# Moving the output-projection products and the router's normalisation steps of a two-block model kernel

## What was changed

The early products of `w_out` for the second token half are ordered anew: chunk 0 and 1 stay among the last steps of the recurrence, in other portions; chunk 2 goes behind the transpose of the late blocks, chunk 3 behind the router's bias (`shift_sum`). `route(0)` goes ahead of `turn_x(1, 0)`. On ScalarE the copy of the first half's partial logits goes ahead of a transpose's copy, and the scaling of the second half's x goes between the two exponentials. On VectorE the product of gain and scale goes behind both sums into x, and the four normalisation operations of the first half's h2, so far all between the two halves' logits, are spread: one between them, one behind them, one after the shares, one after the choice. The three semaphore increments that open the experts go behind the copy of `pgT`.

```diff
--- before.py
+++ after.py
@@ -542,9 +542,9 @@
         RECUR = {(1, 5): [("so", 0, 0, 0)],
                  (2, 2): [("so", 0, 1, 1), ("ws", 1, 0, 1)], (2, 3): [("so", 1, 0, 1), ("ws", 1, 1, 0)], (2, 4): [("so", 1, 1, 0)],
                  (3, 1): [("ws", 2, 0, 2)], (3, 2): [("so", 2, 0, 2)],
-                 "end": [("open", 0, EARLY[:2]), ("ws", 2, 1, 3), ("ws", 3, 0, 3), ("open", 0, EARLY[2:]),
-                         ("so", 2, 1, 3), ("so", 3, 0, 3), ("open", 1, EARLY[:2]), ("ws", 3, 1, 2), ("open", 1, EARLY[2:]),
-                         ("so", 3, 1, 2), ("open", 2, EARLY), ("open", 3, EARLY[:3])]}
+                 "end": [("ws", 2, 1, 3), ("ws", 3, 0, 3), ("open", 0, EARLY[:2]), ("so", 2, 1, 3), ("so", 3, 0, 3),
+                         ("open", 0, EARLY[2:]), ("ws", 3, 1, 2), ("open", 1, EARLY[:4]), ("so", 3, 1, 2),
+                         ("open", 1, EARLY[4:])]}
         MIX_AT = {(3, 4): (0, 0), (3, 5): (0, 1), (3, 6): (0, 2)}
         FIRST_VALUES = {(1, 4): (0, 0), (2, 1): (1, 1)}
         MODS_ROWS = [(0, 16, 24), (0, 24, 48), (1, 16, 48)]
@@ -1892,7 +1892,7 @@
 
             pe.wait_ge(mix_ready, 3)
             mix_turn(1)
-            open_mix(3, EARLY[3:])
+            open_mix(2, EARLY)
             pe.wait_ge(*banks.read_out(("mixT", 1)))
             def shift_router():
                 o = banks.new("rt_shift")
@@ -1940,12 +1940,13 @@
             close_mix(0)
             close_mix(1)
             shift_sum()
+            open_mix(3, EARLY)
             for g in range(2):
                 turn_x(0, g)
             close_mix(2)
             close_mix(3)
+            route(0)
             turn_x(1, 0)
-            route(0)
             route_sum(0)
             turn_x(1, 1)
             route(1)
@@ -2362,8 +2363,8 @@
             for g in range(2):
                 copy_turned(0, g)
             half_squares(1, 0)
+            copy_out(("rt_part", 0), rt_part[:, 0, :], lambda o: o[:, 0:P])
             copy_turned(1, 0)
-            copy_out(("rt_part", 0), rt_part[:, 0, :], lambda o: o[:, 0:P])
             half_squares(1, 1)
             act.sem_inc(squares_ready, 1)
             copy_turned(1, 1)
@@ -2373,10 +2374,11 @@
                 act.activation(rt[:, t, :], rt[:, t, :], ACT.Exp, bias=rstat[:, 4 + t:5 + t], accum_out=rstat[:, 6 + t:7 + t]).then_inc(act_step, 1)
                 act.wait_ge(act_step, act_steps())
                 act.sem_inc(rt_exp, 1)
-            act.wait_ge(rstd_ready, 4)
-            for g in range(2):
-                cs = slice(512 * g, 512 * g + 512)
-                act.activation(h2[:, 1, cs], x[:, 1, cs], ACT.Copy, scale=rstat[:, 3:4]).then_inc(x_normed, 1)
+                if t == 0:
+                    act.wait_ge(rstd_ready, 4)
+                    for g in range(2):
+                        cs = slice(512 * g, 512 * g + 512)
+                        act.activation(h2[:, 1, cs], x[:, 1, cs], ACT.Copy, scale=rstat[:, 3:4]).then_inc(x_normed, 1)
             act.activation(rstat[:, 31:32], half, ACT.Silu).then_inc(act_step, 1)
             act.wait_ge(act_step, act_steps())
 
@@ -3049,36 +3051,23 @@
             V.tensor_tensor(w_rt, w_rt, gain_fm.unsqueeze(2).to_broadcast([P, KT, 32]), ALU.mult).then_inc(dve_step, 1)
             dve.wait_ge(dve_step, dve_steps())
             dve.sem_inc(wrt_scaled, 1)
-            add_mix(1, 0)
-            dve.sem_inc(x1_ready, 1)
-            dve.wait_ge(rows_loaded[0], 32)
-            dve.wait_ge(gain_loaded, 16)
-            V.scalar_tensor_tensor(rows[:, 1, :], rows[:, 1, :], 1.0, gain, ALU.add, ALU.mult).then_inc(dve_step, 1)
-            dve.wait_ge(dve_step, dve_steps())
-            dve.sem_inc(gain_scaled, 1)
-            add_mix(1, 1)
-            dve.sem_inc(x1_ready, 1)
+            for g in range(2):
+                add_mix(1, g)
+                dve.sem_inc(x1_ready, 1)
             dve.wait_ge(*banks.full("rt_bias"))
             V.tensor_copy(rt_bias[:, 0:E1], banks.tile("rt_bias")[:, 0:E1]).then_inc(banks.when_read("rt_bias"), 1)
             dve.wait_ge(*banks.read_out("rt_bias"))
             work, a0, tmp, pos, gat = (aff[0:E1, i, :] for i in range(5))
             V.memset(a0, 1.0).then_inc(dve_step, 1)
             dve.wait_ge(dve_step, dve_steps())
-            def shares_of(t):
-                dve.wait_ge(rt_exp, t + 1)
-                V.reciprocal(rstat[:, 8 + t:9 + t], rstat[:, 6 + t:7 + t]).then_inc(dve_step, 1)
-                dve.wait_ge(dve_step, dve_steps())
-                V.tensor_scalar(rt[:, t, :], rt[:, t, :], rstat[:, 8 + t:9 + t], None, ALU.mult).then_inc(dve_step, 1)
-                dve.wait_ge(dve_step, dve_steps())
-                dve.sem_inc(aff_ready, 1)
-
             for t in range(NT):
                 if t:
-                    for g in range(2):
-                        before_norm(0, g)
-                    shares_of(0)
-                    for g in range(2):
-                        norm2(0, g)
+                    dve.wait_ge(rows_loaded[0], 32)
+                    dve.wait_ge(gain_loaded, 16)
+                    V.scalar_tensor_tensor(rows[:, 1, :], rows[:, 1, :], 1.0, gain, ALU.add, ALU.mult).then_inc(dve_step, 1)
+                    dve.wait_ge(dve_step, dve_steps())
+                    dve.sem_inc(gain_scaled, 1)
+                    before_norm(0, 0)
                 dve.wait_ge(*banks.full(("rt", t)))
                 dve.wait_ge(rstd_ready, 3 + t)
                 V.scalar_tensor_tensor(rt[:, t, :], banks.tile(("rt", t))[:, 0:E1], rstat[:, 2 + t:3 + t], rt_bias[:, 0:E1],
@@ -3087,7 +3076,15 @@
                 V.tensor_reduce(rstat[:, 4 + t:5 + t], rt[:, t, :], AX.X, ALU.max, negate=True).then_inc(dve_step, 1)
                 dve.wait_ge(dve_step, dve_steps())
                 dve.sem_inc(rt_max, 1)
-            shares_of(1)
+            before_norm(0, 1)
+            for t in range(NT):
+                dve.wait_ge(rt_exp, t + 1)
+                V.reciprocal(rstat[:, 8 + t:9 + t], rstat[:, 6 + t:7 + t]).then_inc(dve_step, 1)
+                dve.wait_ge(dve_step, dve_steps())
+                V.tensor_scalar(rt[:, t, :], rt[:, t, :], rstat[:, 8 + t:9 + t], None, ALU.mult).then_inc(dve_step, 1)
+                dve.wait_ge(dve_step, dve_steps())
+                dve.sem_inc(aff_ready, 1)
+            norm2(0, 0)
             dve.wait_ge(*banks.full("affT"))
             o = banks.tile("affT")[0:E1, 0:S]
             for r in range(CAP1 // 8):
@@ -3106,14 +3103,15 @@
             V.tensor_tensor(gat, o, tmp, ALU.mult).then_inc(banks.when_read("affT"), 1)
             dve.wait_ge(*banks.read_out("affT"))
             dve.sem_inc(choice_ready, 1)
+            norm2(0, 1)
+            dve.wait_ge(*banks.full("pgT"))
+            o = banks.tile("pgT")
+            V.tensor_copy(pg_tm, o[:, 0:64].rearrange("p (i t e) -> p i t e", i=2, t=NT)).then_inc(banks.when_read("pgT"), 1)
+            dve.wait_ge(*banks.read_out("pgT"))
             dve.wait_ge(gate1_loaded[0], 48)
             dve.sem_inc(m_hid, 1)
             dve.sem_inc(m_acc, 1)
             dve.sem_inc(m_y, 1)
-            dve.wait_ge(*banks.full("pgT"))
-            o = banks.tile("pgT")
-            V.tensor_copy(pg_tm, o[:, 0:64].rearrange("p (i t e) -> p i t e", i=2, t=NT)).then_inc(banks.when_read("pgT"), 1)
-            dve.wait_ge(*banks.read_out("pgT"))
             with dve.Fori(0, E1) as e:
                 moe1_vector(dve, e)
 
```

## What the kernel has to compute

```python
def rmsnorm(x, g):
    xf = x.astype(F32)
    y = xf * lax.rsqrt(jnp.mean(xf * xf, axis=-1, keepdims=True) + RMS_EPS)
    return (y * g.astype(F32)).astype(x.dtype)

def modulate(h, shift, scale):
    return h * (1 + scale) + shift
```

## Baseline

| what | us |
|---|---|
| median of 3 runs (lowest, highest) | 2141.23 (2139.07, 2144.1) |
| the profiled execution, its own time | 2139.07 |
| span of the profiled execution | 2137.2 |
| PE busy | 1705.2 (80%) |
| VectorE (DVE) busy | 615.9 (29%) |
| ScalarE (ACT) busy | 282.5 (13%) |
| share of the chain: PE, DMA (ring<-in_w_moe alone) | 48%, 46% (45%) |
| `mix_ready` 3 on VectorE, end of its last product (L3026) | 388.3 |
| `close_mix(3)` ends on PE | 399.58 |
| first weight matmul of expert 0 (L618) starts | 419.47 |
| DVE L3056 (gain), ACT L2379 (two scalings together) | 1.23, 1.34 |

### Profiler output for the unedited kernel

The page is one execution under the profiler, slowest core; times in us unless marked ns, Lnnn a source line. Parts: engine busy times, 40 slices in busy tenths (PEclk is TensorE's granted clock), DMA queues, the critical chain, the costliest instruction groups (busy, mean ns, idle before and its releaser), DMA issues.

```text
span 2137.2 us, 27858 instructions
## 1 busy us (share of the span) xinstructions
PE 1705.2 (80%) x11289; PEld 883.4 (41%) x11289; DVE 615.9 (29%) x1280; ACT 282.5 (13%) x592; POOL 100.2 (5%) x137
## 2 busy tenths in 40 slices
PE   6999999865566656666555665999999899999997
PEld 3677777611111111111111111888888433333333
DVE  4755664500000000000000002566613422222222
ACT  3213331200000000000000001113420100000001
POOL 1012221100000000000000001000200000000000
PEclk9999999998888787787888787999999999999999
DMA  9623028799999999999999998466357799999996
GB/s 401 259 79 140 3 98 334 274 423 431 431 432 431 432 432 432 431 430 428 433 433 431 431 432 355 161 233 261 104 192 290 281 422 429 429 428 428 429 427 292
DMA packets 53046, 728.95 MB, mean 341 GB/s; under 512 B 5924, under 2 KB 6372, under 8 KB 10596
## 3 DMA queue, kind: packets, MB, share of 16 engines
q1 hardware_dynamic: 50832, 720.66, 80.6%
q10 hardware_dynamic: 2132, 7.14, 0.9%
HBM read 726.69 MB, written 1.08 MB: 341 GB/s over the span
## 4 chain that ended last, share of the span: by engine, by line
PE 48%; DMA 46%; DVE 3%; issue 1%; ACT 1%; POOL 0%; SPq 0%; DVEq 0%; ACTq 0%; POOLq 0%
DMA ring<-in_w_moe 45%; PE psum L1077 7%; PE psum L912 7%; PE psum L618 4%; PE psum L944 3%; PE psum L1506 2%; PE psum L1515 2%; PE psum L636 2%; PE psum L1229 2%; PE psum L1380 2%; PE psum L923 1%; PE psum L1241 1%; PE psum L1255 1%; PE psum L1794 1%; PE psum L1395 1%
## 5 line engine op out<-in xcount | busy, mean ns | idle before, releaser
L618 PE MATMUL psum<-ring,main 128*32 128x512 f32 x2016 | 324.6, 803 | 198.0 <-DMA ring<-in_w_moe 192.5
L618 PEld LDWEIGHTS psum<-ring,main 128*32 128x32 f32 x2016 | 75.0, 141 | 437.6 <-DMA ring<-in_w_moe 240.2
L912 PE MATMUL psum<-ring,main 128*64 128x512 f32 x1008 | 227.5, 598 | 14.9 <-DMA ring<-in_w_moe 14.1
L636 PE MATMUL psum<-ring,main 128*32 128x512 f32 x1000 | 144.1, 721 | 80.6 <-DMA ring<-in_w_moe 80.6
L678 DVE TENSOR_TENSOR main<-main,psum 128x512 f32<-128x512 f32 x16 | 11.0, 688 | 564.2 <-ACT main L699 564.2
L1077 PE MATMUL psum<-main,ring 128*128 128x256 f32 x768 | 167.6, 379 | 0.0
L1077 PEld LDWEIGHTS psum<-main,ring 128*128 128x128 f32 x768 | 145.4, 190 | 19.9 <-issue 0.5
L912 PEld LDWEIGHTS psum<-ring,main 128*64 128x64 f32 x1008 | 73.8, 137 | 163.6 <-issue 126.2
L944 PE MATMUL psum<-ring,main 128*64 128x512 f32 x480 | 106.3, 595 | 0.9 <-ACT main L1045 0.9
L636 PEld LDWEIGHTS psum<-ring,main 128*32 128x32 f32 x1000 | 32.8, 124 | 175.8 <-DMA ring<-in_w_moe 110.1
L2119 ACT ACTIVATE main<-psum 128x512 f32<-128x512 f32 (+5 forms) x115 | 53.2, 485 | 226.3 <-PE psum L1077 61.8
(11 more groups left out here) (513 smaller groups left out, 2014.8 us busy)
## 6 DMA issues: line engine op xcount, KB each, us to landing
ring<-in_w_moe SPq DMA_DIRECT2D x70, 4096.0 KB, 23.7
ring<-in_w_moe SPq DMA_DIRECT2D x135, 2048.0 KB, 22.3
ring<-in_w_in SPq DMA_DIRECT2D x36, 1024.0 KB, 5.0
ring<-in_w_mod SPq DMA_DIRECT2D x28, 1024.0 KB, 8.2
main<-in_w_mod SPq DMA_DIRECT2D x20, 1024.0 KB, 8.1
ring<-in_w_moe SPq DMA_DIRECT2D x13, 1024.0 KB, 13.5
main<-in_w_moe SPq DMA_DIRECT2D x13, 1024.0 KB, 17.1
ring<-in_w_out SPq DMA_DIRECT2D x8, 1024.0 KB, 6.0
```

Source lines behind the costliest of these rows:

```text
L618: last = mm(psum[32 * j:32 * j + 32, b, :], xg1[:, k, :], w[:, 512 * j:512 * j + 512], start=k == 0, stop=k == KT - 1)
L636: last = mm(psum[q:q + 32, BANK_Y, :], hidT[:, P * (f % 4) + 32 * (f // 4):P * (f % 4) + 32 * (f // 4) + 32], w[:, r, 512 * g:512 * g + 51 ...
L912: last = nc.tensor.matmul(psum[CAP2 * u:CAP2 * u + CAP2, b, :], xg2[:, 4 * h + k, CAP2 * u:CAP2 * u + CAP2], w[u][:, k, :], start=h == 0 a ...
```

## Timing with the edit

Change in run time: +0.65%.

The changed kernel takes 2153.95 us (median; 2149.68 to 2160.37), the kernel before 2141.23: a ratio of 1.0065, 95% interval 1.005 to 1.0081, so it is slower by 12.7 us. That lies above the forecast range, and it is three times the forecast loss of 4.4 us. The profiled execution has a span of 2149.9 us against 2137.2. PE in the lines is TensorE, DVE VectorE, ACT ScalarE, POOL GpSimd; `...` marks lines left out.

A forecast was written before the change was run, and what follows sets the result against it. Transfers were taken to set the time once the experts run. The choice 3.3 us later plus 0.4 us made 3.7 us at the first expert matmul, 2141.2 becoming about 2145; with a clock risk, forecast 2145.6 us, 8 in 10 within 2141.0 to 2150.0.

The forecast's parts named there:

- What carries a delay to the end: First expert matmul, at 419.47 us: a later start reaches the end nearly one to one; an earlier one up to some 2.5 us.
- Reordering the recurrence gives about 0.3 us: Last steps of the recurrence, ahead of mix_ready: the new order of early products was to gain about 0.3 us.
- The products moved behind `mix_ready`: 9 of 21 block products go behind mix_ready: 1.4 plus 2.8 us, last close_mix from 399.58 to about 403.4 us.
- the side risk: TensorE idle about 3 us before mix_ready: a granted clock of 0.50 would add 2 to 4 us, chance a third.
- The sign on which the risk was built: Profile of the kernel before: an idle of 3.01 us at 404.8 us went with a granted clock of 0.50.
- The router part: Between the two logits: about 2.2 us of waiting freed, against gain product 1.23, one L3031 and ScalarE's scalings 1.34 us.
- 0.4 us more: Behind the choice: 0.4 us more for the normalisation operation ahead of the pgT copy, giving 3.7 us at the first expert matmul.
- The hole in the weight stream: Before expert 0 frees slots: the prefetch has run dry by 420 us, DMA share 0.54 at 175 GB/s.

## Review

### Why the prediction was wrong

The forecast had the direction right (slower) and was wrong in size: 4.4 us were forecast and 12.7 measured. The main cause of the measured outcome is that the first matmul of expert 0, which opens the steady weight stream, starts 13.5 us later (432.95 us instead of 419.47), with the loss spread over three parts; the largest, 6.0 us, is TensorE at 1.2 GHz instead of 2.4 for some 13 us at the end of the recurrence. For that start the forecast had a gain of 0.3 us in the recurrence, a loss of 4.2 from the moved products and a gain of some 0.2 in the router, 3.7 in all; measured, from a common mark ahead of them, are losses of 6.0, 4.9 and 2.7, 13.6 in all.

1. **What carries a delay to the end: right.** The prediction said that a later first expert matmul reaches the end nearly one to one, since the prefetch has run dry by then. It came 13.5 us later and the span grew by 12.7. From the first to the last matmul of that kind it took 0.9 us more (880.7 and 879.8 us), and from there to the end 1.7 us less.

2. **"Reordering the recurrence gives about 0.3 us": the step that failed.** It was reckoned with the durations of a full clock, and the clock was put down as a risk only behind the idle ahead of `mix_ready`. In the changed kernel the clock fell at about 372 us, amid the recurrence, and stayed at half until 385; the part from the last step ahead of the recurrence's end to the transpose of its output took 25.8 us instead of 19.8. The groups of instructions between 371.5 and 385.2 us took 13.7 us; the same groups took about 7.3 in the kernel before, an estimate from their starts there. So the clock cost 6.3 us, and what is left of the part's 6.0 us is the forecast gain of 0.3. With that reordering alone the kernel was 5.5 us slower (2146.08 against 2140.54), with the same fall of the clock. With the old order kept and other parts of the change made, the same part took 19.8 us at full clock, or 21.3 with a short fall. The early products of `w_out` looked like mere filling of waits. They were also the dense work (128x256) among small products of 64x64 and 128x64, and with fewer of them there the clock fell for longer. Putting matmuls whose output nobody reads into the changed kernel bears this out in steps, with one profiled execution each: two of them, in the idle of 0.70 us, delayed the fall by some 4 us and cut it to 10; ten, in three places, cut it to 3 us and the part to 22.2 us, at a total of 2147.18 us although TensorE did more. The busy share in the profile does not show the difference. The kernel before and the one with the router part alone have the same order of TensorE's work there and were busy for 4.89 and 5.00 of 5 us in the same two windows; the clock was 1.00 and 1.00 in the one, 0.90 and 0.76 in the other. What exactly makes the clock fall stays open; the old order stands near the edge too.

3. **The products moved behind `mix_ready`: right in kind, with the clock as the side risk that came true.** Expected were 4.2 us of added matmuls for the last close of the accumulation, and with a chance of one third a lower clock behind the idle of 3 us. The part from the transpose to that close grew by 4.9 us. With the idle filled and the clock at 1.00 throughout it grew by 3.2 (14.39 against 11.17 us): some of the added work fits under waits. The other 1.7 us are the clock, 28 instructions that took 7.90 us instead of 6.21; that is below the 2 to 4 us named. The move alone cost 6.75 us in all (2147.29 against 2140.54). The sign on which the risk was built, the idle of 3.01 us at 404.8 us in the kernel before, does not show an idle that lowers the clock: it was already 0.57 between 403.5 and 404.0 us, ahead of that idle.

4. **The router part: mis-sized.** The forecast took it as almost even: 2.2 us of VectorE waiting freed, against operations put into the path at their full-speed durations. Measured, the part from the end of the last `close_mix` to the first MAX8 of the choice takes 11.7 us instead of 8.7. The second logits were indeed taken up earlier (with the router part alone 4.96 us after the last close, instead of 6.71). But ScalarE's scalings now come ahead of its second exponential, so GpSimd's four operations of 128x512 start earlier and run beside VectorE's last ones. With the router part alone the product of 16 numbers took 0.92 and 1.10 us instead of 0.23, a normalisation product 1.71 instead of 0.75, the other 1.72 instead of 0.69, in all 3.5 us. With GpSimd's operations left out as well, all of these were short again, the part took 8.32 us, and the total was that of the kernel before (2139.07 against 2139.14). The router part alone cost 4.1 us (2144.61 against 2140.54); its profiled execution also had 1.6 us from a short fall of the clock ahead of it. In the changed kernel itself the stretching is 2.5 us (0.92, 1.00 and 1.81 us instead of 0.23, 0.23 and 0.75); another 0.6 us is the second logits' wait for a GpSimd operation of 128x1, which took 1.00 us instead of 0.19 beside the product of gain and scale. Behind the first MAX8, where the forecast had 0.4 us more, the path is 0.3 us shorter. A sign was there before the change: the scan of 256 numbers took 1.70 us beside GpSimd's work, and takes 0.68 when GpSimd is done. The Trainium skill, "GPSIMD Engine Reference", section 1, says that GpSimd's way to SBUF is shared with VectorE, with contention for VectorE instructions in a two-port mode or with two SBUF inputs. The trace agrees: the scan and the two-input products are stretched, while MAX8, with one input, stays at 0.42 us beside GpSimd's work. The product of 16 numbers with one number is stretched too; in which mode it ran no run here shows.

5. **The hole in the weight stream.** The forecast named one hole, at the start of expert 0. It grew: the DMA share is 0.38 and 0.27 for 10 us in the changed kernel, where the kernel before had one window of 5 us at 0.54. The late last close opened a second one, 0.83 and 0.72 from 405 to 415 us. The second costs nothing by itself, since the loads have run dry again (0.27) before expert 0 begins to free slots.

The parts made one by one add up to 6.3 + 6.1 + 2.9 = 15.3 us at the start of expert 0 (the last without its fall of the clock), and to 13.6 together. Of the difference 0.6 us lies in the part up to the transpose: with the reordering alone the transpose waited 0.66 us behind TensorE's own early products, which the changed kernel no longer has there. The other 1.0 us lies between the last close and the first MAX8.

### What to carry to other kernels

Matmuls that fill TensorE's waits in a latency-bound chain can also keep up the clock for the small products around them, as here; before they are moved, price the chain at half clock as well, and read the granted clock of narrow windows rather than the busy share. When an engine is let go earlier, look for whom it will then run beside: here ScalarE's earlier scalings started GpSimd in the middle of VectorE's critical steps. Changing one part at a time, with the path cut at fixed marks, shows which part of a combined change loses.

### What the runs showed of the hardware

- The granted clock can fall while TensorE is busy nearly all the time. In the changed kernel an idle of 0.70 us stood some 2 us ahead of the fall; with that idle filled it fell too, after 5.00 and 4.93 of 5 us busy, and with the router part alone after 5.00 and 4.89. In the changed kernel it then stayed at 0.50 for some 13 us, all of them busy with small products and few dense ones. The Trainium skill, "TensorE: Matmul & The Clock Gate", Part 1, says that the gate is set "based on how busy the PE has been recently"; by the busy time of the profile's windows alone the trace does not bear that out, since the kernel before and the one with the router part alone had the same 4.89 us with clocks of 1.00 and 0.90.
- After an idle of 3.16 us, with dense products behind it, the clock was low for about 3 us, from 1.2 us after the idle's end. In an idle of 4.08 us it fell already after some 2.2 us, and was low for some 7.
- A VectorE operation on 16 numbers a partition, normally 0.23 us, took up to 1.10 us while GpSimd worked on 128x512, and ended with GpSimd's operation. The stretching goes the other way too: in the changed kernel a VectorE product of 128x512 that began at 416.76 us kept its 0.69 us, and GpSimd's operation that began at 416.94 took 1.64 us instead of 1.27.
- The executions spread over 10.7 us for the changed kernel (2149.7 to 2160.4) and over 6.5 for the one before (2137.6 to 2144.1). The fall of the clock alone does not explain it: with the reordering alone, where the clock fell for as long, they spread over 5.5 us (2143.3 to 2148.7). The cause stays open, as only one execution of each kernel was profiled.
